# One stream of gathered expert rows across the stages, and a new split of the attention around it

## The edit

One object, `Stream`, holds the ring of gathered rows, the picks in use, the partial sums and the semaphores over all stages. The stages are: attention of chunks 0 to 2; picks of chunks 0, 1 and 2, with stream positions 0 to 199 from the moment the picks of chunk 0 are stored; attention of chunks 3 to 7 with positions 200 to 609; and the last stage with positions 610 to 2047 and the picks of chunks 3 to 7. A position is one gather; 256 positions make a chunk. In the attention stage ("split") half of a v row goes through TensorE and half through VectorE. GpSimd issues up to 8 gathers beyond a stage's end. The ring has 8 slots, and 10 in the last stage. Picks, gates, x and h of every chunk go through HBM. The small table ring for the picks has 3 slots instead of 5, the attention's tables have 3 slots instead of 5. The folded weights arrive transposed from the host (as inputs), so the fold's transposes of the memory query weight, the PEER query weight and the keys are gone. `w_out` times its gain is computed once and kept in HBM.

```diff
+LEAD = 22
+ORDER = [("u", k) for k in range(LEAD)]
+for _k in range(PICKS - LEAD):
+    ORDER += [("u", LEAD + _k), ("v", _k)]
+ORDER += [("v", k) for k in range(PICKS - LEAD, PICKS)]
+RING = 8
+WIDE_RING = 10
...
+class Stream:
...
+    def ahead(self, until):
+        c = until // GATHERS
+        end = until + RING if until >= GATHERS * c + LOAD_PICKS_AT + 1 else min(until + RING, GATHERS * (c + 1))
+        return min(end, CHUNKS * GATHERS)
...
+    def gpsimd(self, until):
+        pool = self.nc.gpsimd
+        for n in range(self.at["gpsimd"], until):
+            c, p = divmod(n, GATHERS)
+            kind, k = ORDER[p]
+            m = self.before[n]
+            if m is not None:
+                if ORDER[m % GATHERS][0] == "u":
+                    pool.wait_ge(self.u_used, PICKS * (m // GATHERS) + ORDER[m % GATHERS][1] + 1)
+                else:
+                    pool.wait_ge(self.v_pe, self.pe_through[m])
+                    if self.mode(m) == "split":
+                        pool.wait_ge(self.v_dve, self.dve_through[m])
...
+            pool.indirect_dma_start(out=self.row(n), out_offset=None,
...
+    def vector(self, until):
...
+            if kind == "u":
...
+                dve.tensor_tensor_reduce(row, row, self.x[:, :], 1.0, 0.0, ALU.mult, ALU.add,
+                                         self.dots[:, k:k + 1]).then_inc(self.u_used, 1)
+            elif self.mode(n) == "split":
...
+                half = slice(BANK, D)
+                dve.scalar_tensor_tensor(self.h[:, half], row[:, half], self.coeff[:, k:k + 1], self.h[:, half], ALU.mult,
+                                         ALU.add).then_inc(self.v_dve, 1)
...
+    def tensor(self, until):
...
+            made = self.pe_through[n]
+            pe.wait_ge(self.diagonal_ready, made)
+            self.wait_row(pe, n)
+            row = self.row(n)
+            for at in range(0, self.pe_columns(n), BANK):
+                last = pe.matmul(self.acc[:, at:at + BANK], self.diagonal[:, made % DIAGONALS, :], row[:, at:at + BANK],
+                                 start=(n == group[0]), stop=(n == group[-1]))
+            last.then_inc(self.v_pe, 1)
...
@@ fold_weights
-                elif kind == "turn_peer":
-                    pe.wait_ge(peer_loaded, 16)
-                    for t in range(DT):
-                        last = pe.transpose(to[:, P * t:P * (t + 1)], w_big[:, t, P * i:P * (i + 1)], ident[:, :])
...
@@ attend
-def attend(nc, io, keep, first, end, live=None):
+def attend(nc, io, keep, first, end, ident=None, stream=None, until=0):
...
+            weights = np.array([nb + 3 + (PROJECT_BLOCKS if i > 0 and u == PROJECT_AT else 0) for i, u, nb in ALL_UNITS])
+            TAIL = 8
+            rows_until = [start + int(c) for c in np.floor((until - TAIL - start) * np.cumsum(weights) / weights.sum())]
...
                 if not (t > 0 and u in (TURN_AT, PROJECT_AT)):
                     weigh(n)
+                if stream is not None:
+                    stream.tensor(rows_until[n])
...
-def make_first_picks(nc, io, live):
...
+def pick_chunks(nc, io, stream, chunks, events, until, resident):
...
+            for position, f, name in events:
+                stream.vector(position)
+                step(f, name)
+            stream.vector(until)
...
+def spread(names, f, start, until):
+    return [(start + i * (until - start) // len(names), f, name) for i, name in enumerate(names)]
...
+def first_two(until):
...
+    events = [(0, 0, name) for name in EARLY_STEPS + peers_beside_keeps()]
+    for name in LATE_STEPS:
+        events.append((0, 0, name))
+        events += [(0, 1, other) for other in beside.get(name, [])]
+    events.append((0, 0, "open"))
+    events += [(0, 1, name) for name in peers_beside_keeps()]
+    return events + spread(LATE_STEPS, 1, 0, until)
...
+PICK_012, ATTEND_37 = 200, 610
+STAGES = [(PICK_012, "pe"), (ATTEND_37, "split"), (CHUNKS * GATHERS, "pe")]
...
-        attend(nc, io, keep, 0, 2)
-        live = Picks(x=sb("live_x", [P, D]), h=sb("live_h", [P, D]), expert=sb("live_expert", [P, PICKS], U32),
-                               gate=sb("live_gate", [P, PEER_HEADS, TOPK]))
-        make_first_picks(nc, io, live)
-        attend(nc, io, keep, 2, CHUNKS, live)
-    attend_memory_and_experts(nc, io)
+            attend(nc, io, keep, 0, 3)
+            sb, _, sem = allocators(nc, outer)
+            stream = Stream(nc, io, sb, sem, STAGES)
+            third = spread(EARLY_STEPS + peers_beside_keeps() + LATE_STEPS, 2, 84, PICK_012)
+            pick_chunks(nc, io, stream, [0, 1, 2], first_two(80) + third, PICK_012, False)
+            attend(nc, io, keep, 3, CHUNKS, stream.ident, stream, ATTEND_37)
+        pick_chunks(nc, io, stream, [3, 4, 5, 6, 7], one_by_one([ATTEND_37, 751, 1006, 1262, 1518], 1774), CHUNKS * GATHERS, True)
...
-        "peer_w_q": np.asarray(peer_w_q)[0],
+        "peer_w_q_t": np.asarray(peer_w_q)[0].T,
```

More of the change, by code:

```diff
@@ L49, with allocators @@
 NOWHERE = -1e30
[L52 to L58, removed]
 class PickBuffers:
     pass
-def allocators(nc, ctx, stage=""):
+def allocators(nc, ctx, stage="", side="left"):
     def sb(name, shape, dt=F32):
-        return ctx.enter_context(nc.sbuf_tensor(name + stage, shape, dt))
+        return ctx.enter_context(nc.sbuf_tensor(name + stage, shape, dt, side=side))
     def ps(name, shape):
@@ L85, in allocators @@
     return sb, ps, sem
+LEAD = 22
[3 more added lines that the diff above has]
+ORDER += [("v", k) for k in range(PICKS - LEAD, PICKS)]
+GATHERS = len(ORDER)
+U_AT = {k: p for p, (kind, k) in enumerate(ORDER) if kind == "u"}
+GELU_AT = {U_AT[TOPK * h + TOPK - 1] + 2: h for h in range(PEER_HEADS)}
+COEFF_AT = {U_AT[TOPK * h + TOPK - 1] + 6: h for h in range(PEER_HEADS)}
+END_SUM_AT, END_ROOT_AT, END_OUT_AT, END_STORE_AT = 2, 4, 9, 12
@@ L89, in shape_constants, with need @@
+def need(eng, semaphore, value):
+    if not (isinstance(value, int) and value <= 0):
+        eng.wait_ge(semaphore, value)
 def shape_constants():
@@ L154, in fold_weights @@
         keys_loaded = sem("f_keys_loaded")
-        peer_loaded = sem("f_peer_loaded")
+        peer_loaded = [sem(f"f_peer_loaded{i}") for i in range(2)]
         eps_set = sem("f_eps_set")
@@ L169, in fold_weights @@
         tasks += [("mem_values", kt) for kt in range(DT)]
[L170 to L180, removed]
+        tasks += [("mem_scores", n) for n in range(2 * MEM_HEADS)]
+        tasks += [("peer_scores", i) for i in range(PEER_TABLES)]
+        by_dve = {"mem_t", "mem_scores", "peer_scores"}
         emptied_at = {}
@@ L717, in attend @@
-        w_gained = sem("a_w_gained")
+        ident_loaded = sem("a_ident_loaded")
+        gain_loaded = sem("a_gain_loaded")
+        w_gained, w_kept = sem("a_w_gained"), sem("a_w_kept")
         eps_set = sem("a_eps_set")
         q_mla_loaded, q_dil_loaded = sem("a_q_mla_loaded"), sem("a_q_dil_loaded")
-        causal_loaded = sem("a_causal_loaded")
-        bias_loaded = [sem(f"a_bias_loaded{i}") for i in range(SLOTS)]
+        table_loaded = [sem(f"a_table_loaded{i}") for i in range(SLOTS)]
@@ L786, in _ @@
-            store_h1(COUNT - 1)
-            if live is not None:
-                sp.wait_ge(u_used, PICKS)
-                sp.dma_start(gain_final[:, :], io["norm_final_row"].partition_broadcast(P)).then_inc(gain_loaded, 16)
-                sp.wait_ge(out_ready, 1)
-                sp.dma_start(io["out"][0], live.h[:, :]).then_inc(out_stored, 16)
-                sp.wait_ge(out_stored, 16)
+            for i in range(1, SLOTS):
+                load_table(i)
+            if stream is None:
+                sp.dma_start(gain_mix[:, :], io["grp_norm"]).then_inc(gain_loaded, 16)
+                sp.dma_start(w_out[:, :, :], io["w_out"].rearrange("(t p) n -> p t n", p=P)).then_inc(w_loaded, 16)
+            else:
+                sp.dma_start(w_out[:, :, :], io["w_out_gained"]).then_inc(w_loaded, 16)
@@ new lines, in _ @@
+            load_residual(0)
+            for n, (t, u, nb) in enumerate(ALL_UNITS):
+                sp.wait_ge(shifted, n + 1)
+                if u >= HEADS - 1:
+                    i = TABLES * t + (u - HEADS + 1) + SLOTS
+                    if i < TABLES * COUNT:
+                        load_table(i)
+                if u == HEADS - 1 and t + 1 < COUNT:
+                    load_mla_q(t + 1)
+                if u == UNITS - 1 and t + 1 < COUNT:
+                    load_dil_q(t + 1)
+                if u == STORE_AT and t > 0:
+                    store_h1(t - 1)
+                    load_residual(t)
+                if stream is None and n == UNITS - 1:
+                    sp.wait_ge(w_gained, DT)
+                    sp.dma_start(io["w_out_gained"], w_out[:, :, :]).then_inc(w_kept, 16)
@@ L954, in _ @@
                                    ALU.mult).then_inc(w_gained, 1)
-            if live is None:
-                return
-            def gather(p):
-                if p >= ROW_SLOTS:
```

(135 more changed lines are left out.)

1134 lines of the change are left out of this document (502 added, 632 removed).

## The computation

```python
h = x + mixed @ w_out                        # mixed: 8 causal MLA heads and 8 dilated heads, each group normed
h = h + memory_attention(rms_norm(h, ...))   # 4 heads over 256 memory tokens
xn = rms_norm(h, norm_ffn)
q = (xn @ w_q).reshape(C, 8, 2, 128)         # 8 PEER heads, two halves each
s = einsum('chpd,hpnd->chpn', q, sub_keys)   # 128 keys for each half
top_s, top_i = top_k(s, 16)
cand = top_s[:, :, 0, :, None] + top_s[:, :, 1, None, :]
best_s, best_j = top_k(cand.reshape(C, 8, 256), 16)
expert = ia * 128 + ib                       # one of 16384 experts; 8 x 16 = 128 picks for a token
g = softmax(best_s)
u = u_tab[expert]                            # 128 rows of 1024 floats for each token
a = gelu(einsum('cd,chkd->chk', xn, u))
out = rms_norm(h + einsum('chk,chkd->cd', g * a, v_tab[expert]))
```

## Where the time went without the edit

| what | before |
|---|---|
| time, median of 3 runs | 4204.35 us |
| time of the profiled execution | 4185.32 us |
| its span | 4183.5 us |
| TensorE matmul busy | 3303.3 us, 79% |
| VectorE busy | 2151.0 us, 51% |
| GpSimd busy | 2249.9 us, 54% |
| read and written in HBM | 1251 MB, mean 299 GB/s |
| software DMA queue (the gathers) | 1073.87 MB |

### Profiler output for the unedited kernel

The page is one execution under the profiler, slowest core; times in us unless marked ns, Lnnn a source line. Parts: engine busy times, 40 slices in busy tenths (PEclk is TensorE's granted clock), DMA queues, the critical chain, the costliest instruction groups (busy, mean ns, idle before and its releaser), DMA issues.

```text
span 4183.5 us, 31321 instructions
## 1 busy us (share of the span) xinstructions
PE 3303.3 (79%) x9256; PEld 1621.7 (39%) x9256; DVE 2151.0 (51%) x4539; ACT 848.3 (20%) x1841; POOL 2249.9 (54%) x2068
## 2 busy tenths in 40 slices
PE   8779987846899973987797698779769877976777
PEld 6744444324566641432342243234224323422222
DVE  0321111374787653566556546655664665566443
ACT  1211112112333321211211221121112112111111
POOL 0000000004665535777777777777777777777775
PEclk9989996875887676999999899989989998998999
DMA  7520111817898859999999999999999999999998
GB/s 288 187 81 25 31 66 58 274 43 257 297 330 278 275 204 405 373 366 370 373 357 387 360 366 367 373 359 353 392 358 365 370 383 363 353 388 359 410 407 336
DMA packets 372270, 1253.40 MB, mean 300 GB/s; under 512 B 38160, under 2 KB 63632, under 8 KB 369680
## 3 DMA queue, kind: packets, MB, share of 16 engines
q0 software_dynamic: 294912, 1073.87, 68.1%
q1 hardware_dynamic: 77200, 177.66, 11.9%
HBM read 1219.80 MB, written 31.59 MB: 299 GB/s over the span
## 4 chain that ended last, share of the span: by engine, by line
PE 25%; DMA 21%; issue 8%; POOL 5%; DVE 1%; ACT 1%; POOLq 0%; SPq 0%; ACTq 0%; DVEq 0%
PE e_acc L1636 18%; DMA e_ring<-peer_v,e_expert_v 17%; PE e_product L1289 7%; POOL e_ring L1550 5%; DMA e_ring<-peer_u,e_expert_u 4%; DVE e_ring L1611 0%; ACT e_diagonal L1576 0%; ACT e_rows_t L1113 0%; ACT e_rows L1118 0%; PE e_turned L1275 0%; DVE e_work L1590 0%; DVE e_place_f L1243 0%; DVE e_work L1240 0%; DVE e_mem_stat L1170 0%; DMA e_h_next<-next_h 0%
## 5 line engine op out<-in xcount | busy, mean ns | idle before, releaser
L1636 PE MATMUL e_acc<-e_ring,e_diagonal 128*128 128x512 f32 x3584 | 1716.9, 613 | 590.5 <-ACT e_diagonal L1576 341.4
L1611 DVE CUSTOM_DVE_ANT_0 e_ring<-e_ring,e_x 128x1024 f32<-128x1024 f32 x896 | 1095.7, 1226 | 1052.8 <-DMA e_ring<-peer_u,e_expert_u 1050.9
L1636 PEld LDWEIGHTS e_acc<-e_ring,e_diagonal 128*128 128x128 f32 x3584 | 653.4, 193 | 1613.0 <-issue 1142.9
L1550 POOL DMA_INDIRECT e_ring<-peer_v,e_expert_v x896 | 960.5, 1072 | 359.6 <-issue 214.8
L1550 POOL DMA_INDIRECT e_ring<-peer_u,e_expert_u x896 | 944.7, 1054 | 380.8 <-issue 182.6
L1576 ACT ACTIVATE e_diagonal<-e_ident,e_coeff 128x128 f32<-128x128 f32 x896 | 327.3, 396 | 1040.3 <-PE e_acc L1636 867.6
L953 POOL TENSOR_SCALAR a_w_out<-a_w_out,a_gain_mix 128x1024 f32<-128x1024 f32 x16 | 17.5, 1115 | 963.5 <-DMA a_w_out<-w_out 963.5
L999 PEld LDWEIGHTS a_heads_out<-values,a_probs_t 128*128 128x128 f32 x1152 | 196.4, 256 | 83.7 <-ACT a_probs_t L831 57.1
L999 PE MATMUL a_heads_out<-values,a_probs_t 128*128 128x64 f32 x1152 | 210.1, 346 | 16.7 <-ACT a_probs_t L831 16.6
L962 POOL DMA_INDIRECT a_rows<-peer_v,live_expert x128 | 166.3, 1299 | 100.6 <-DVE a_dots L908 65.0
L962 POOL DMA_INDIRECT a_rows<-peer_u,live_expert x128 | 160.7, 1255 | 104.2 <-DVE live_h L914 55.6
(11 more groups left out here) (264 smaller groups left out, 2768.6 us busy)
## 6 DMA issues: line engine op xcount, KB each, us to landing
e_halves_first<-peer_scores SPq DMA_DIRECT2D x8, 2048.0 KB, 11.8
e_ring<-peer_u,e_expert_u POOLq DMA_INDIRECT x896, 6.6
e_ring<-peer_v,e_expert_v POOLq DMA_INDIRECT x896, 6.6
p_w_in<-w_in SPq DMA_DIRECT2D x8, 1104.0 KB, 13.2
f_w_big<-w_mem_kv SPq DMA_DIRECT2D x4, 2048.0 KB, 16.3
f_w_big<-peer_w_q SPq DMA_DIRECT2D x1, 8192.0 KB, 22.8
peer_scores<-f_stage_s SPq DMA_DIRECT2D x16, 512.0 KB, 3.5
a_w_out<-w_out SPq DMA_DIRECT2D x2, 4096.0 KB, 14.1
```

The costliest lines, as they stand in the source:

```text
L1550: pool.indirect_dma_start(out=ring[:, n % RING, :], out_offset=None, in_=table, in_offset=bass.IndirectOffsetOnAxis(ap=expert[:, k:k + 1], ...
L1611: dve.tensor_tensor_reduce(row, row, live.x[:, :], 1.0, 0.0, ALU.mult, ALU.add, dots[:, k:k + 1]).then_inc(u_used, 1)
L1636: last = pe.matmul(acc[:, BANK * c:BANK * (c + 1)], diagonal[:, k % DIAGONALS, :], ring[:, (GATHERS * t + p) % RING, BANK * c:BANK * (c + ...
```

## Measured

The kernel now needs 2.0% more time.

The changed kernel takes 4273.47 us (median of 10 runs, 4256.68 to 4300.65) beside 4190.44 us of the kernel before in the same sessions: a ratio of 1.0203, 95% interval [1.0165, 1.0242]. It is slower, by 83 us.

The account below looks back on a forecast made before the run. The prediction took the DMA engines to bound the last stage and moved rows into stages with idle DMA: start 905 us, picks to 1260, attention to 1950, last stage 2150, making 4100; forecast 4105 us, range 4010 to 4205.

Parts of the forecast that it names:

- The sum of the prediction: Whole kernel: rows start near 905 us, picks end near 1260, attention at 1950, last stage adds 2150; 4100 us.
- The v products beside the attention: 155 us of TensorE.: Attention of five chunks: 205 v products of at least 613 ns add 155 us to about 470 us of TensorE.
- TensorE and the DMA overlap, the attention stage takes 690 us.: Attention of five chunks: TensorE at about 470 + 155 us and DMA at 660 us, both near their limits; 690 us.
- The rival named in the prediction: Attention: low-clock TensorE waits in order, loads add up; stage about 820 us, total 4230 us; slower by over 1%: 0.11.
- the DMA estimate: Attention of five chunks: 410 rows with about 30 MB of other loads ask the DMA for 660 us.
- Rows start near 905 us.: Before the picks: start at 905 instead of 980 us; fold saves 30 us, third attention chunk adds about 50 us.
- The picks beside 200 rows take 355 us.: Pick stage: 200 rows, 282 us, plus third chunk's tables, 43 us, with some loss; ends near 1260 us.
- The last stage takes 2150 us.: Last stage: 1438 rows 2030 us, tables 43, h, x, gains and outputs some 60, end about 15; 2150 us.

Follow-up runs that it names:

- old split of the stages: Changed kernel with stages divided as before: chunks 0 and 1 attended first, chunks 2 to 7 beside positions 80 to 354; 4281.54 us, ratio 1.026.
- old spacing of the pick steps: Changed kernel, but last-stage pick steps of chunks 4 to 7 stand at the kernel before's positions instead of evenly over 45% of an interval; 4255.84 us, ratio 1.0205.

## Looking back

### Why the prediction was wrong

The prediction was 4105 us, faster by 2%; the change measured 4273 us, slower by 2.03%. Its frame, that the rows are bound by the DMA engines and that the attention left them idle, was right as a limit. It failed at two steps. It took the products of the v rows beside the attention as 155 us of TensorE that would hide behind the DMA; they took 241.6 us, held back the attention and the gathers, and cost about 51 us. And it let the rows start 61 us too early and the stages around the attention run nearly at the DMA limit; with the first error taken away the kernel was still no faster than the one before.

**The main cause.** Beside the attention the change gives one half of each v row to TensorE, by way of a diagonal that ScalarE makes, where the kernel before added v rows on VectorE alone. With v rows put back on VectorE alone, and nothing else, the changed kernel took 4221.9 us, a ratio of 1.0082 [1.004, 1.0124] instead of 1.0203 [1.0165, 1.0242]: about 51 of the 83 us lost. With the old split of the stages the same edit took 4281.54 to 4222.99 us. The edit takes away the products and ScalarE's diagonals together, so which of the two weighs more is not separated. How it costs is read from TensorE's groups in the attention of the changed kernel, 1361 to 2078 us (busy us, mean ns, then the engine's idle time ahead of them):

```profile
L360 PE MATMUL a_acc<-s_ring,s_diagonal 128*128 128x512 f32 x410 | 241.6, 709 | 78.4 <-DMA s_ring<-peer_v,s_expert 48.2 <-ACT s_diagonal L246 29.6
L1167 PE MATMUL a_heads_out<-values,a_probs_t 128*128 128x64 f32 x960 | 128.0, 286 | 13.3 <-ACT a_probs_t L1035 12.9 <-DVE a_mixed L1079 0.3
```

and from the waits of the same stretch (who waited for whom, us in total, times, longest):

```profile
POOL s_ring L213 <- PE a_acc L360: 82.8, 60, 14.8
DVE s_h L297 <- DMA s_ring<-peer_v,s_expert: 78.8, 66, 11.9
ACT s_diagonal L246 <- PE a_acc L360: 72.7, 22, 15.8
...
POOL s_ring L213 <- DVE s_h L297: 45.2, 36, 6.6
```

The products hold TensorE's queue for 241.6 + 78.4 = 320 of 717 us, work and waits for the row and the diagonal together. A row's slot comes free only when both halves are done, so the gathers wait for TensorE (82.8 us) and for VectorE's half (45.2 us), and the DMA share stays at 0.93. How much of the 43 us that the stage lost is the products' own time and how much the waits was not separated.

**Without the v products.** The sum of the prediction was 4100 us: rows from 905, picks beside 200 rows 355, attention 690, last stage 2150. The trace with v rows on VectorE alone ends at 4211 us: rows from 960, then 395, 674 and 2182 us. So 111 us of the miss are there without the products: 55 for the start, 40 for the picks, -16 for the attention, 32 for the last stage. And what the new split was to bring did not come. Laid beside the old split, both with v rows on VectorE, the stretch from the first gather to the end fell from 3308 to 3251 us at a DMA rate of 360 instead of 350 GB/s, but the first gather moved from 905 to 960 us, behind the third chunk's attention: 57 us won, 54 lost, and 4222 us against 4223. The sum counted what full DMA engines win; it put the start at 905 us with three chunks attended ahead of it, which the runs reached with two.

**Step by step**, with the prediction's terms:

- *The v products beside the attention: 155 us of TensorE.* This term was mis-sized. The page counts two instructions for one product of 512 columns (410 for 205 rows), so one costs 241.6 / 205 = 1.18 us and not 613 ns. The same could be read before the change, where 896 rows of two halves stood as 3584 instructions in 1716.9 us: 0.96 us a half.
- *TensorE and the DMA overlap, the attention stage takes 690 us.* It took 717. The rival named in the prediction, in-order waits that make the loads add up, was the right one in kind; its 820 us was too much. With VectorE adding the rows the stage took 674 us at 369 GB/s, near the 660 us that the DMA estimate gave.
- *Rows start near 905 us.* They started at 966. The fold and the projection ended 12 us earlier, not 30. The picks of the first chunk were ready 188 us after their stage began (765 to 952.7 us) instead of 155 us (725 to 879.9 us), and only then can the stream open. One likely reason shows in the waits: h has one buffer, which takes the gain row and the next chunk's h in turn, so VectorE waited 24.8 us for the gain and ScalarE 37.9 us for h between 765 and 966 us. These are the instructions that write the experts in the kernel before and in the changed one:

```profile
L1247 DVE SCALAR_TENSOR_TENSOR live_expert<-e_place_f_first x1: 293/293/293, 879.9 to 879.9; 128x128 uint32<-128x128 f32 x1
```

```profile
L1530 DVE SCALAR_TENSOR_TENSOR e_best_at<-e_place_f x8: 280/286/293, 952.7 to 3875.4; 128x128 uint32<-128x128 f32 x8
```

- *The picks beside 200 rows take 355 us.* They took 395. With 15 MB of the third chunk's tables left out the stage still took 372 us, at a lower DMA rate: so more than bytes holds it. That it is the chain of pick steps, in which the engines also use the rows, in order, was argued and not tested. The whole kernel did not gain by it (4262.54 us, ratio 1.0195 [1.0112, 1.0278]).
- *The last stage takes 2150 us.* It took 2211 (2078 to 4289 us). Its start ran at 327 GB/s over 296 us, and the 1024 gathers from position 768 took 1517 us against 1482 before. With x and h stored and loaded at 8 of their 1024 columns (narrow round trips) these gathers took 1484 us, but the ratio was 1.0221 [1.0132, 1.031]; with the old spacing of the pick steps they took 1504 us, and the ratio was 1.0205 [1.0128, 1.0282]. With neither edit, and only other stages changed, they took 1489 to 1521 us, so neither shows a cause.

The misses are 61, 40, 27 and 61 us in the order of the stages, 189 us together, which is the way from the sum of 4100 to the span of 4289 (the median is 4273). The v products hide in the stage whose own miss is the smallest: it was put at 690 us, and took 674 without them.

**What stays open.** With the v rows on VectorE alone the kernel stands 36 us above the kernel before in the same sessions. With narrow round trips besides it took 4213.95 us, 1.0049 [1.0012, 1.0085] of the kernel before; the intervals overlap, so bytes may take some 10 us or none, and the rest was not attributed. The traces say where it lies: with v rows on VectorE, gather 768 is issued at 2333 us (new split) and 2340 us (old split), in the kernel before at 2339 us, and the rest takes 1878 and 1874 us against 1844 (new split, old split, the kernel before):

```profile
2333.00:4211.30 1878.30, 1463.62 (x3191) 572.39 (x3189) 1030.28 (x2208) 334.34 (x817) 1357.37 (x1280) 0.97 0.96 369
```

```profile
2340.00:4213.40 1873.40, 1470.77 (x3188) 573.85 (x3186) 1029.70 (x2208) 334.46 (x817) 1353.80 (x1280) 0.96 0.97 370
```

```profile
2339.00:4183.50 1844.50, 1452.55 (x3203) 580.13 (x3201) 1039.83 (x2220) 346.73 (x834) 1356.67 (x1280) 0.96 0.97 370
```

What is left is lost behind that position, in the last stage. Undoing the split of the stages gave nothing (1.026 with products, 1.0112 without). Separate buffers for h and the gain in the first picks were not tried.

A page of the Trainium skill bears on the limit. "DMA: Bandwidth & Descriptors", section Specifications, puts the HBM limit of one core at about 358 GB/s, half of what a stack shared by two cores gives, and a vendor's derate at 368. The traces here, of one core alone, hold 365 to 371 GB/s over stretches of more than a millisecond with the DMA engines 97% busy, so they stand above the first figure, and the measurement decides.

### What to carry to other kernels

When idle DMA time is to be filled with streamed work, ask which in-order queue each new consumer joins: a row of which TensorE, behind ScalarE's diagonal, and VectorE each use a half frees its slot only when the later of them is done, and here the gathers waited for it though each engine's busy share left room. Moving that work to one engine, though its own instruction is longer (1287 against 751 ns on VectorE), was the faster choice. Set what a fuller stage wins against what the new order delays: here 57 us against 54. Size a product by dividing a group's busy time by the pieces of work, not by the instruction count, and price the time until a stream can open as a latency chain.

### What the runs showed of the hardware

The granted clock of TensorE moved against the time of the stage. In the attention of chunks 3 to 7 it was 0.89 with the v products and 0.64 with v rows on VectorE; in that of chunks 2 to 7 under the old split 0.87 and 0.71. The Trainium skill, "TensorE: Matmul & The Clock Gate", in the section What's actually happening, names two levels of this clock, 1.2 and 2.4 GHz, and none between; the means of 0.64 and 0.89 lie between 0.5 and 1.0 and fit a mix of both.

In the attention of chunks 3 to 7 the groups of the attention's own products add up to 411.6 us of TensorE beside the v products and to 575.1 us without them. Leaving the v products out thus made the attention's own TensorE work some 160 us longer, and the stage was still 43 us shorter. One of its groups, in the run without v products (the same group stands at 128.0 us, 286 ns above):

```profile
L1170 PE MATMUL a_heads_out<-values,a_probs_t 128*128 128x64 f32 x960 | 188.2, 373 | 19.8 <-ACT a_probs_t L1038 13.7 <-DVE a_mixed L1082 6.1
```
